# Mixer weights split into rounded halves, memory's norm in the feed-forward stage, one matrix of decays

### Which function is being tuned?

```python
for l in range(DEPTH):                       # DEPTH = 2
    h = swiglu(rms_norm(x, norm_pre[l, 0]), ffn1_gate[l], ffn1_up[l], ffn1_down[l])
    x = x + 0.5 * rms_norm(h, norm_post[l, 0])
    h = parallel_head_groups(rms_norm(x, norm_pre[l, 1]), ...)        # the mixer
    x = x + rms_norm(h, norm_post[l, 1])
    h = memory_cross_attention(rms_norm(x, norm_pre[l, 2]), rms_norm(mem, mem_norm[l]), ...)
    ...

def parallel_head_groups(u, cos, sin, w_in, ..., w_out):
    rq, rk, rv, rg, qkv, z, a, bl = jnp.split(u @ w_in, IN_SPLITS, axis=-1)
    o_ret = retention_group(rq, rk, rv, rg, cos, sin, ret_log_gamma)  # 4 heads of 128
    o_gdn = gdn_group(qkv, z, a, bl, ...)                             # 4 heads of 128
    return jnp.concatenate([o_ret, o_gdn], axis=-1) @ w_out

def gdn_group(qkv, z, a, bl, ...):
    qkv = silu(centred_depthwise_conv(qkv, conv_w))       # 5 taps
    q, k = l2n(q) * GDN_HEAD_DIM ** -0.5, l2n(k)          # each head's rows to length 1
    g, beta = -exp(a_log) * softplus(a + dt_bias), sigmoid(bl)
    ...  # in both directions:

def gdn_direction(q, k, v, g, beta):
    g = cumsum(g)
    decay = exp(where(tril, g[:, None] - g[None, :], -inf))
    lower = where(strict, (k * beta) @ k.T * decay, 0)
    u, w = triangular_solve(lower, [v * beta, k * beta * exp(g)])
    qk = q @ k.T * decay
    ...
```

### What was edited?

Every slab of the mixer is cut into two rounded halves and multiplied by `mm3`. The six q, k, v slabs join the list of slabs that are cut ahead, so the feed-forward stage in front cuts the first of them and leaves its normed rows as halves (`x_hl`). For the other slabs the high half goes to free parts of the arena, or to a second slot of the ring that is lent for it. The two first q, k, v slabs are computed by rows of tokens and transposed. The memory's load and norm move into the feed-forward stage in front. The lengths of q and k are no longer multiplied into q and k: their reciprocals are taken on 128 x 8 values and go into `beta`, and the length of q into the final norm's epsilon. ScalarE makes one matrix exp(-|difference|) per direction and tile, from which both triangles are taken, in two buffers; before, VectorE made two clamped differences and ScalarE two exponentials. The first tap of the convolution moves from VectorE to ScalarE.

```diff
+            for i in range(6):
+                plan_cut((("mixer", l), "qkv", i), columns(a["w_in"][l], 2048 + 256 * i))
...
+        MIX_CUTS = [("ab", 0)] + MEM_JOBS + JOB_SLABS + [("w_out", k) for k in range(4)]
+        def mix_cut_hi(e, r, to):
+            for n in range(e.cuts.get(r, 0), to):
+                key = MIX_CUTS[n]
...
+                e.op.copy(hi, ring_t[:, slot_of((r,) + key), 0:hi.shape[1]]).then_inc(hi_cut.step(r, *key), 1)
+        def mix_cut_lo(e, r, to):
...
+                e.op.tensor_tensor(w_lo[:, s, 0:size], ring_t[:, s, 0:size], hi.bitcast(F32), SUB).then_inc(lo_cut.step(r, *key), 1)
+        def split_T(e, key, w, cut_at, src, after, product, among, until_):
...
+            for j in range(2):
+                for k in range(KD):
+                    m = mm3(e.op, psum[:, b, 256 * j:256 * j + 256], [w[i][:, k, P * j:P * j + P] for i in range(2)],
+                            [src[i][:, k, :] for i in range(2)], k == 0, k == KD - 1)
...
+        def mix_out(e, r, k, t, between=None):
...
+                    m = mm3(e.op, psum[:, 2 * t + n, :], [x_hl[:, 2 * k + j, i, P * t:P * t + P] for i in range(2)],
+                            [w[i][:, j, half(n)] for i in range(2)], k + j == 0, k + j == 4)
...
         def mixer_sync(e, l):
+            fetch_cuts(e, until(r, 2))
             get("ab", 0)
-            for i in range(6):
-                get("qkv", i)
...
+            for job in JOB_SLABS:
+                get(*job)
+                lent[r, job] = ring.lend((r, job, "hi"), range(NFIX), [product.at(r, *job)])
...
         def mixer_tensor(e, l, ready, turn):
-                project_tile(e, (r, "qkv", 0), first[0], t, ready, product)
+                    m = rows_product(e, key, b, 256 * i, t, ready)
...
             def job_tensor(name, i):
-                if name == "r":
-                    project_T(e, (r, "r", i), KD, xnT, all_ready, product, WORK6, moved("r", i))
-                elif name in ("v", "g", "z"):
-                    project_N(e, (r, name, i), KD, xnT, all_ready, product, WORK6, moved(name, i))
+                if (name, i) in JOB_SLABS:
+                    (split_T if name == "r" else split_N)(e, (r, name, i), mix_parts(r, (name, i)), mix_lo(r, (name, i)), x_part,
+                                                          all_ready, product, WORK6, moved(name, i))
...
         def mixer_scalar(e, l):
+                for h in range(HEADS):
+                    m = S.activation(dec[:, h, :], per_head(bank("sums_across", c))[:, h, :], ACT.Abs, bias=m_Gn[:, c, h:h + 1], scale=-1.0)
...
-                S.activation(m_dec[:, 0], m_dec[:, 0], ACT.Exp, scale=-1.0).then_inc(moved.step(r, "decay_L", c), 1)
-                S.activation(m_dec[:, 1], m_dec[:, 1], ACT.Exp).then_inc(moved.step(r, "decay_QK", c), 1)
+                S.activation(dec, dec, ACT.Exp, scale=-1.0).then_inc(moved.step(r, "decay", c), 1)
...
         def mixer_vector(e, l):
-                V.reciprocal(norm_s, norm_s).then_inc(made.step(r, "inverse", i), 1)
-                V.scalar_tensor_tensor(sl, sl, HD ** -0.5 if i < 2 else 1.0, norm_s, MUL, MUL).then_inc(made.step(r, "unit", i), 1)
+            V.reciprocal(m_inv2, m_len[:, :, 4:8]).then_inc(made.step(r, "inverse", 2), 1)
...
+            if r[0] == "ffn1":
+                fetch_cuts(e, ahead_of(r, 15, following))
+                memory_sync(e, r[1])
...
-        FOLLOWING = {("ffn1", 0): False, ...
+        FOLLOWING = {("ffn1", 0): True, ...
```

More of the change, by code:

```diff
@@ L131, in take, with lend @@
         return s, before
+    def lend(self, key, among, until):
+        s = next(n for n in self.order if n in among)
+        self.order.remove(s)
+        self.order.append(s)
+        self.of[key] = (s, 0)
+        before, self.done[s] = self.done[s], until
+        return before
     def landed(self, key):
@@ L375, in arena_left, with ring_left @@
         def arena_left(r):
-            return all_of(("arena", "mixer", r[1]) if r[0] == "cross" else ("arena", "mixer2", 0))
+            if r[0] == "mlp":
+                return all_of(("arena", "mixer2", 0))
+            return all_of(("arena", "mixer", r[1]))
+        def ring_left(r):
+            return arena_left(r) + ([out_product.at(("mixer", r[1]), 3, 1, 1)] if r[0] == "cross" else [])
         def spent(key):
+            if key[0][0] == "mixer":
+                return mix_product.at(*key)
             return PE_OF[key[0][0]].at(*key, "spent")
@@ L807, in late_steps, with memory_sync, memory_scalar, memory_tensor @@
             return range(min(2 * (i - 3), LATE_STEPS), min(2 * (i - 2), LATE_STEPS)) if i > 2 else ()
+        mem_scratch = memkT[:, :, :].rearrange("p (t k) n -> p t (k n)", t=NT)
+        def memory_sync(e, l):
+            for point in ([late_made.at("vecs")] if l == 0 else all_of(("cross", l - 1))):
+                e.wait_ge(*point)
+            e.op.dma_start(memv[:, :, :], a["mem"][0].rearrange("(t p) d -> p t d", p=P)).then_inc(memory_landed, 16)
+        def memory_scalar(e, l, i):
+            if i == 7:
+                e.wait_ge(memory_landed, 16 * (l + 1))
+                if l == 0:
+                    e.wait_ge(*late_made.at("rest", "cos", 4))
+                for t in range(NT):
+                    root_scalar(e, ("memory", l), t, memv, mem_scratch, [])
+            elif i == 8:
+                for t in range(NT):
+                    norm_scalar(e, ("memory", l), t, memv, mem_scratch, None, False)
+        def memory_tensor(e, l, i):
+            if i in (9, 10):
+                norm_tensor(e, ("memory", l), i - 9, mem_scratch, WORK4)
+        def memory_vector(e, l, i):
+            if i == 7:
+                for t in range(NT):
+                    root_vector(e, ("memory", l), t)
+            elif i in (9, 10):
+                norm_vector(e, ("memory", l), i - 9, xnT, vec_at["mem_norm"] + 8 * l, False)
+        def memory_pool(e, l):
+            for t in range(NT):
+                root_pool(e, ("memory", l), t)
         carve = Carver(HIDDEN - D, SCRATCH)
@@ L1206, in inverses_pool @@
                     if n == 0:
-                        for point in st["clear"]:
+                        for point in st["clear"]["LM"]:
                             e.wait_ge(*point)
@@ new lines, in build, with mix_hi @@
+        JOB_SLABS = [FIRST_JOB] + [j for point_jobs in MIX_JOBS for j in point_jobs if j[0] in ("r", "v", "g", "z")]
+        MIX_CUTS = [("ab", 0)] + MEM_JOBS + JOB_SLABS + [("w_out", k) for k in range(4)]
+        mem_at, job_at, out_at = (lambda n: 1 + n), (lambda n: 9 + n), (lambda n: 19 + n)
+        MEM_HI = [None, HI_X, HI_L, HI_QK, None, HI_X, None, HI_X]
+        lent = {}
+        def mix_hi(r, key):
+            name, i = key
+            whole = xnT_rounded[:, :, :].rearrange("p k t -> p (k t)")
+            if name == "ab":
+                return m_ab_hi
+            if name in ("mk", "mv"):
+                h = MEM_HI[MEM_JOBS.index(key)]
+                return arena_rounded[:, 0:SLAB] if h is None else w_hi[:, h, :]
+            if name == "w_out":
+                raw_at = 4096 + 12 * TOK
+                return (whole, arena_rounded[:, raw_at:raw_at + SLAB], arena_rounded[:, 0:SLAB], arena_rounded[:, SLAB:2 * SLAB])[i]
+            return w_lo[:, ring.of[(r, key, "hi")][0] if Signal.known else 0, :]
@@ new lines, in mix_hi_clear @@
+        def mix_hi_clear(r, key):
+            name, i = key
+            if name in ("mk", "mv"):
+                n = MEM_JOBS.index(key)
+                same = [m for m in range(n) if MEM_HI[m] == MEM_HI[n]]
+                if same:
+                    return [mix_product.at(r, *MEM_JOBS[same[-1]])]
+                if MEM_HI[n] is None:
+                    return []
+                return [mix_product.at(r, "qkv", i) for i in range(6) if cut_no[(r, "qkv", i)] % NHI == MEM_HI[n]]
+            if name == "w_out":
+                return ([inv_product.at(r, 3, "w", len(LEVELS) - 1)], [ret_product.at(r, "scores", 3)],
+                        [mix_product.at(r, "u", 3)], [mix_product.at(r, "u", 3)])[i]
+            return lent.get((r, key), [])
@@ new lines, in mix_parts @@
+        def mix_parts(r, key):
+            s, n = slot_of((r,) + key), 16 if key[0] == "ab" else D if key[0] == "w_out" else 256
+            size = P if key[0] == "ab" else SLAB
+            return [v.rearrange("p (k n) -> p k n", n=n) for v in (mix_hi(r, key), w_lo[:, s, 0:size])]
+        def mix_cut_hi(e, r, to):
+            for n in range(e.cuts.get(r, 0), to):
+                key = MIX_CUTS[n]
+                hi = mix_hi(r, key)
+                e.wait_ge(*ring.landed((r,) + key))
+                for point in mix_hi_clear(r, key):
+                    e.wait_ge(*point)
+                e.op.copy(hi, ring_t[:, slot_of((r,) + key), 0:hi.shape[1]]).then_inc(hi_cut.step(r, *key), 1)
+            e.cuts[r] = max(to, e.cuts.get(r, 0))
@@ new lines, in mix_cut_lo, with mix_lo @@
+        def mix_cut_lo(e, r, to):
```

(134 more changed lines are left out.)

301 lines of the change are left out of this document (174 added, 127 removed).

### What does the profiler show before the change?

One profiled execution on the slowest core, in us unless ns is written; L12 is line 12 of the kernel. 1 busy time (PEld: TensorE's weight loads), 2 busy tenths in 40 slices (PEclk: granted clock), 3 DMA queues, 4 the chain that ended last, 5 costly groups with the idle time before them and its releaser, 6 DMA issues.

```text
span 1994.2 us, 25758 instructions
## 1 busy us (share of the span) xinstructions
PE 1898.9 (95%) x10906; PEld 1624.8 (81%) x10906; DVE 1021.7 (51%) x1512; ACT 819.0 (41%) x1250; POOL 216.7 (11%) x207
## 2 busy tenths in 40 slices
PE   6999999999899999999999999889999999888998
PEld 5888888897688888888888889677888888757887
DVE  4676464142556556656455223446665342455654
ACT  5555422141455445544432133246545244225442
POOL 0000015231000000000001432100000021120000
PEclk9999999999999999999999999999999999699999
DMA  9554543411436554655353421335565442015561
GB/s 321 183 190 127 180 131 102 127 43 64 149 113 195 189 190 158 214 187 190 117 161 113 120 85 44 115 117 172 184 188 186 124 149 85 1 54 200 190 190 64
DMA packets 210811, 284.79 MB, mean 143 GB/s; under 512 B 7896, under 2 KB 186249, under 8 KB 210569
## 3 DMA queue, kind: packets, MB, share of 16 engines
q1 hardware_dynamic: 210697, 283.15, 44.5%
HBM read 282.09 MB, written 1.05 MB: 142 GB/s over the span
## 4 chain that ended last, share of the span: by engine, by line
PE 80%; DVE 6%; issue 4%; ACT 3%; POOL 3%; DMA 2%; SPq 1%; POOLq 0%; DVEq 0%; ACTq 0%
PE psum L873 18%; PE psum L1311 9%; PE psum L875 8%; PE psum L457 7%; PE psum L459 7%; PE psum L458 7%; PE psum L1337 6%; PE psum L1246 2%; PE psum L1262 2%; PE psum L1346 2%; PE psum L1325 2%; DVE weights_lo L409 2%; PE psum L872 1%; PE psum L541 1%; PE psum L1251 1%
## 5 line engine op out<-in xcount | busy, mean ns | idle before, releaser
L873 PE MATMUL psum<-x_hi_lo,weights_hi 128*128 128x512 f32 x1504 | 525.2, 398 | 2.6 <-DVE arena L993 2.6
L409 DVE TENSOR_TENSOR weights_lo<-weight_ring,weights_hi 128x2048 fp32r<-128x2048 f32 x180 | 406.7, 2290 | 138.2 <-ACT weights_hi L402 138.0
L875 PE MATMUL psum<-x_hi_lo,weights_lo 128*128 128x256 f32 x1316 | 369.3, 281 | 0.0
L402 ACT CAST weights_hi<-weight_ring 128x2048 fp32r<-128x2048 f32 x180 | 337.0, 1907 | 22.5 <-DVE xnT L1918 10.3
L873 PEld LDWEIGHTS psum<-x_hi_lo,weights_hi 128*128 128x128 f32 x1504 | 273.7, 188 | 56.0 <-DVE weights_lo L409 3.0
L875 PEld LDWEIGHTS psum<-x_hi_lo,weights_lo 128*128 128x128 f32 x1316 | 248.7, 189 | 7.6
L879 ACT COPY arena<-psum 128x256 f32<-128x256 f32 x188 | 69.3, 372 | 296.7 <-PE psum L873 296.1
L457 PE MATMUL psum<-weights_hi,h_hi_lo 128*128 128x512 f32 x480 | 187.7, 391 | 1.1 <-DVE h_hi_lo L2759 1.1
L459 PE MATMUL psum<-weights_hi,h_hi_lo 128*128 128x512 f32 x480 | 186.9, 389 | 0.0
L458 PE MATMUL psum<-weights_lo,h_hi_lo 128*128 128x512 f32 x480 | 186.8, 389 | 0.0
L1311 PE MATMUL psum<-xnT,weight_ring 128*128 128x256 f32 x768 | 170.3, 382 | 2.4 <-ACT arena L1690 2.4
(11 more groups left out here) (440 smaller groups left out, 2804.9 us busy)
## 6 DMA issues: line engine op xcount, KB each, us to landing
weight_ring<-in_ffn_gate SPq DMA_DIRECT2D x44, 1024.0 KB, 5.5
weight_ring<-in_ffn_up SPq DMA_DIRECT2D x44, 1024.0 KB, 5.4
weight_ring<-in_ffn_down SPq DMA_DIRECT2D x44, 1024.0 KB, 4.9
weight_ring<-in_w_in SPq DMA_DIRECT2D x44, 1024.0 KB, 5.8
weight_ring<-in_mlp_w SPq DMA_DIRECT2D x32, 1024.0 KB, 5.5
weight_ring<-in_w_out SPq DMA_DIRECT2D x12, 1024.0 KB, 4.9
weight_ring<-in_xattn_k SPq DMA_DIRECT2D x8, 1024.0 KB, 5.3
weight_ring<-in_xattn_v SPq DMA_DIRECT2D x8, 1024.0 KB, 5.1
```

Of the source, the lines that this page charges most:

```text
L402: e.op.copy(hi_of(key), ring_t[:, slot_of(key), :]).then_inc(hi_cut.step(key), 1)
L409: e.op.tensor_tensor(w_lo[:, slot_of(key), :], ring_t[:, slot_of(key), :], hi_of(key).bitcast(F32), SUB).then_inc(lo_cut.step(key), 1)
L873: m = T.matmul(psum[:, b, :], part(0, k), flat(x_hl[:, k]), start=k == 0, stop=k == KD - 1)
L875: T.matmul(psum[:, b, 256:512], part(1, k), x_hl[:, k, 0, :], start=False, stop=False)
```

### How long did it take before?

| what | value |
|---|---|
| median of 3 runs | 1999.45 us (1998.84 to 1999.89) |
| the profiled execution | 1996.2 us, its span 1994.2 us |
| PE busy | 1898.9 us, 95% of the span |
| DVE, ACT, POOL busy | 1021.7, 819.0, 216.7 us |
| chain that ended last | PE 80%, DVE 6%, issue 4%, ACT 3%, POOL 3%, DMA 2% |
| mean granted TensorE clock | 0.981 |
| first mixer stage | about 207 to 532 us of the span |

### Did it help?

The kernel now needs 2.9% less time.

The changed kernel takes 1942.45 us (median of 4 runs, 1935.55 to 1944.04), the kernel before 1999.14 us on the same chip: a ratio of 0.9713, 95% interval 0.9687 to 0.9738, or 57 us less. The profiled execution took 1942.51 us, its span 1940.4 us.

A forecast was written before the change was run, and what follows sets the result against it. TensorE was taken to bound the mixer: 32 us saved per layer, less 2 to 3 at the stage's end and 2 to 3 for ring slots, leaves about 27, 54 in all: 1945 us, range 1928 to 1968.

The forecast's parts named there:

- TensorE's saving, 32 us per layer: In the mixer, three rounded matmuls replace each float32 product in 24 slabs and 4 output slabs, saving 32 us per layer.
- What TensorE saves should come off the time: TensorE bounds the mixer, so its saving, 64 us in both layers, shortens the time if the new cuts arrive before needed.
- The new cuts fit: In the mixer, 28 slab cuts add 53 us on ScalarE and 64 on VectorE per layer; VectorE's some 180 fit in 290.
- The shorter decays lie beside products that fill TensorE anyway: In the mixer, making the decays with less work was credited with no gain, since products fill TensorE meanwhile.
- the lengths priced at nothing: In the mixer, the wide reciprocals' removal counted only as room on VectorE for the cuts, with no time gain of its own.
- 2 to 3 us per layer of waiting because a slab's high half borrows a second slot of the ring: In the mixer, lent ring slots leave little slack when two slabs follow each other: 2 to 3 us per layer deducted.
- The stage's end: Cross stage's cuts still wait for the arena and stay on the chain; the output projection's last 2 to 3 us aren't won.
- The memory's norm only moves: Moving the memory's norm out of the mixer only takes its transposes to another TensorE-bound stage; no gain was counted.

### Why was the prediction right in its number and half right in its reasons?

The main cause of the 57 us: rounded products in the mixers, 32 to 38 us, and lighter work on VectorE for the lengths and the decays, another 32 to 38 us, less about 16 us for the rest of the change (among it the cuts, and the memory's norm in the stages in front). Two of the 24 projections of a layer stayed rounded in this comparison. With float32 products put back alone the kernel took 1980.6 us; with the old lengths and decays put back alone, 1980.5 us; with both, 2012.9 us, 16 us more than before the change; with neither, 1942.5 us. The sum is 16 - 32 - 38 = -54 us; the 2.5 us to the measured 57 are that the kernel before took 1996.6 us beside those runs and 1999.1 us beside the changed kernel.

- **TensorE's saving, 32 us per layer: right.** Its busy time fell by 35.3 us in the first mixer and 33.8 in the second. A memory slab went from 6.91 to about 5.85 us. The excess over 32 goes with what was left out of the sum: the first two projections, done by rows instead of tiles of 128 columns, and the memory's transposes, which left. The Trainium skill, page "FP8 and Floating Point Precision", section TensorE Precision Notes, says that true FP32 takes 4 passes through the array; an estimate from that count is that three passes save a quarter. The trace is near it, but below. One float32 product of 256 columns took 6.91 / 16 = 0.43 us, 3.6 times the 0.12 us of a rounded one, so three rounded ones are 0.36 us and save 17%.
- **"What TensorE saves should come off the time": right for about three quarters.** With float32 products back, TensorE's work in the first mixer rose by 26 us and the stage by 20. With one of the three products left out, TensorE's work would have fallen by 49 us per layer and the time by 85 to 99 us; it fell by 43, as waits grew and the granted clock in the first mixer went from 0.98 to 0.94.
- **"The new cuts fit": the step that failed.** The prediction compared busy sums, some 180 us of VectorE in 290 (167.5 in 287.4 were measured), and took the cuts as free beyond 2 to 3 us. But VectorE takes its work in order, and a cut of 2.3 us stands in front of whatever comes next: TensorE waited 3.1 us for the first memory slab's cut, which stood behind the convolution. That the cuts were not free is also what the kernel with float32 products and the old lengths and decays points to, which takes 16 us more than before. By its profile about 10 us lie in the two mixers and 7 us in the feed-forward stages in front of them. They hold more than the cuts: the memory's norm, the place where the old work was put back, and small savings against them. A kernel without any cuts was not tried, so their own price is open.
- **"The shorter decays lie beside products that fill TensorE anyway", and the lengths priced at nothing: wrong.** It fits the kernel before: there the chain beside the lengths was TensorE's work alone, and beside the decays, where the chain did run over the clamped differences, TensorE was busy for 28.2 of 28.9 us. In the changed kernel, where the cuts share VectorE's queue, the same work is paid for. With the decays made by two differences again the kernel took 20 us more, with the wide work on the lengths 21, with both 38. Both cost 32 us with float32 products too, so it is not the shorter products that put them on the path; that the cuts do is argued from the chains, not tested.
- **2 to 3 us per layer of waiting because a slab's high half borrows a second slot of the ring: the size was near, the place was not.** TensorE waits 4.0 us per mixer for cuts; 3.1 of it is the first memory slab, whose cut is queued behind the convolution, and which borrows no slot. Only the other 0.9 is at a slab of retention, which does. After the stall the clock was lower, too (last section).
- **The stage's end: right.** The cross stage's three cuts take the same 8.6 us on the chain as before.
- **The memory's norm only moves: nearly right.** The feed-forward stages in front grew by 3.8 and 1.8 us; its transposes are 1.75 us. In the first about 1 us was there already before the first down projection, and 0.7 is a new wait for the hidden activations.

That the time came within 3 us of the 1945 us forecast is luck, for the errors nearly cancelled. The products brought 32 to 38 us where 64 were forecast, the rest of the change cost about 16 us where 10 were deducted, and the lighter work won 32 to 38 us that were not counted at all. Whether the two gains help each other is not settled: both together are worth 70 us (2012.9 to 1942.5), each alone 32, and the 6 us between is about as wide as the intervals of the ratios.

### What carries over to other kernels?

When a change moves work onto a second engine, don't compare its busy sum with the stage: write down which instructions of that engine's in-order queue the first engine waits for, and what the new work stands in front of. Relief that looks worth nothing in the old profile, because products cover it, can be worth as much as the main saving once that engine carries the change's own cost. The Trainium skill, page "Perfetto Trace Analysis", section Optimization Strategy, says that the most contended engine may change between regimes of one kernel; here the chain lay on VectorE before the memory's products and on TensorE in the inverses, whose 102.43 us it filled.

### What did the runs show of the hardware?

A wait of 3 us on TensorE was followed by a lower clock, and so cost more than itself. The timeline of PE in the changed kernel at the first memory slab:

```profile
257.17 0.95 PE L1676 MATMUL psum<-consts,arena 128*128 128x1 f32 x8
261.27 0.58 PE L479 MATMUL psum<-arena_rounded 128*128 128x256 f32 x1 [3.14 <-DVE weights_lo L1550]
261.64 0.42 PE L480 MATMUL psum<-xnT_rounded,arena_rounded 128*128 128x256 f32 x1
261.86 0.41 PE L481 MATMUL psum<-arena_rounded,weights_lo 128*128 128x256 f32 x1
262.07 0.41 PE L479 MATMUL psum<-arena_rounded 128*128 128x256 f32 x1
```

After the idle time the matmuls start 0.21 us apart instead of 0.12. The windows after the wait give the granted clock, the third number from the end (ahead of it the stretch, its length and the busy us of PE, PE's weight load, DVE, ACT and POOL, behind it the DMA share and GB/s):

```profile
261.30:265.00 3.70, 3.70 (x17) 3.70 (x18) 3.70 (x8) 1.71 (x1) 0.81 (x1) 0.50 0.13 41
265.00:270.00 5.00, 5.00 (x36) 5.00 (x35) 5.00 (x9) 2.43 (x2) 0.00 (x0) 0.77 0.00 0
```

It is 0.50, the lower level of 1.2 GHz, right after the wait, and 0.77 in the 5 us that follow. About 6 us at the lower level (3.7, and 2.3 of the 5 to make 0.77) lose some 2.6 us, an estimate from the two spacings.

The same shows in the price of the old work. With the old lengths and decays both put back beside rounded products, the first mixer took 19.6 us longer (287.4 to 307.0). Of these, 12.8 us are idle time of TensorE, and 6.8 us are longer busy time for the same 2128 instructions (272.2 to 279.0), at a granted clock of 0.95 after 0.98. So about a third of the price came with the clock, and not with the waits themselves.

The stage `mixer2`, which the change leaves alone but for a transposed matrix and addresses, took 229.4 to 238.4 us in the profiles of these kernels. The same stretch of it, 204 to 216 us after its start, is this window in the kernel before:

```profile
1762.81:1774.81 12.00, 10.66 (x89) 7.93 (x88) 7.40 (x25) 3.23 (x10) 3.58 (x4) 1.00 0.01 1
```

and in the changed kernel:

```profile
1705.93:1717.93 12.00, 11.08 (x64) 9.30 (x63) 4.78 (x15) 2.47 (x7) 2.76 (x3) 0.58 0.00 1
```

A granted clock of 0.58 against 1.00, and 64 matmuls against 89 in the same 12 us: a second drop of the clock in this stage. The profile of the kernel before has only the first one, some 130 to 180 us into the stage. What set it off was not tested; 4 us of one profile either way are no sign of a change here.
